# A two-layer hybrid step: norms spread per token and head by GpSimd, modulation sums kept as rows, and one of each token's two expert rows added during the experts

**Profiler page.** One profiled execution on the slowest core, in us unless ns is written; L12 is line 12 of the kernel. 1 busy time (PEld: TensorE's weight loads), 2 busy tenths in 40 slices (PEclk: granted clock), 3 DMA queues, 4 the chain that ended last, 5 costly groups with the idle time before them and its releaser, 6 DMA issues. The chain is left out here.

```text
span 1624.5 us, 32451 instructions
## 1 busy us (share of the span) xinstructions
PE 1436.1 (88%) x12863; PEld 1160.0 (71%) x12863; DVE 1151.1 (71%) x1501; ACT 738.2 (45%) x1130; POOL 264.7 (16%) x278
## 2 busy tenths in 40 slices
PE   4679999799999998889999997688999999999981
PEld 1446667799999997566666666577788888888860
DVE  1149973699777736586777787663788988888974
ACT  3112323532323233452452452243677877777862
POOL 4331110422222220111101101012010111110111
PEclk8789998899999988999999998797999999999995
DMA  9696652387766412201011010044989999999983
GB/s 327 206 354 209 214 191 52 111 273 244 242 198 223 158 44 80 72 21 44 28 30 44 8 45 4 21 160 153 380 341 403 364 365 363 367 385 392 367 290 142
DMA packets 157419, 321.47 MB, mean 198 GB/s; under 512 B 13155, under 2 KB 104629, under 8 KB 151157
## 3 DMA queue, kind: packets, MB, share of 16 engines
q1 hardware_dynamic: 129590, 200.79, 34.4%
q0 software_dynamic: 26416, 114.28, 20.4%
q10 hardware_dynamic: 1296, 4.72, 0.7%
HBM read 298.63 MB, written 24.25 MB: 199 GB/s over the span
## 5 line engine op out<-in xcount | busy, mean ns | idle before, releaser
L3240 DVE TENSOR_TENSOR gate_up_low<-expert_gate_up,gate_up_high 128x1408 fp32r<-128x1408 f32 x107 | 168.8, 1621 | 22.0 <-ACT gate_up_high L3164 21.5
L3064 PE MATMUL banks<-gate_up_high,gathered_split 128*128 128x512 f32 (+1 forms) x432 | 166.7, 386 | 7.6 <-issue 4.0
L3066 PE MATMUL banks<-gate_up_high,gathered_split 128*128 128x512 f32 (+1 forms) x432 | 163.8, 379 | 0.0
L3065 PE MATMUL banks<-gate_up_low,gathered_split 128*128 128x512 f32 (+1 forms) x432 | 163.1, 378 | 0.0
L3164 ACT ACTIVATE gate_up_high<-expert_gate_up 128x1408 fp32r<-128x1408 f32 x107 | 143.9, 1374 | 28.4 <-PE banks L3066 18.7
L3236 DVE TENSOR_TENSOR down_low<-front,down_high 128x1024 fp32r<-128x1024 f32 x99 | 119.0, 1221 | 52.2 <-ACT down_high L3157 52.1
L3157 ACT ACTIVATE down_high<-front 128x1024 fp32r<-128x1024 f32 x99 | 102.4, 1052 | 78.2 <-PE banks L3066 61.3
L1368 DVE SCALAR_TENSOR_TENSOR mod_sums<-next_mod_w,silu_cond,mod_sums 128x2048 f32<-128x2048 f32 x48 | 125.5, 2661 | 2.0 <-DMA mod_sums<-in_mod_b 2.0
L1217 PE MATMUL banks<-ffn_in_high,gate_up_w_high 128*128 128x384 f32 x352 | 119.3, 339 | 4.6 <-DVE ffn_in_low L1349 4.6
L1219 PE MATMUL banks<-ffn_in_high,gate_up_w_low 128*128 128x384 f32 x352 | 119.0, 338 | 0.0
L1218 PE MATMUL banks<-ffn_in_low,gate_up_w_high 128*128 128x384 f32 x352 | 118.9, 338 | 0.0
(11 more groups left out here) (464 smaller groups left out, 3281.2 us busy)
## 6 DMA issues: line engine op xcount, KB each, us to landing
front<-in_moe_w_down POOLq DMA_DIRECT2D x99, 512.0 KB, 5.7
expert_gate_up<-in_moe_w_up SPq DMA_DIRECT2D x57, 704.0 KB, 8.6
expert_gate_up<-in_moe_w_gate SPq DMA_DIRECT2D x57, 704.0 KB, 9.4
next_mod_w<-in_mod_w POOLq DMA_DIRECT2D x24, 1024.0 KB, 5.2
late_w<-in_mod_w POOLq DMA_DIRECT2D x16, 1024.0 KB, 5.4
mixed_by_channel<-in_moe_w_up SPq DMA_DIRECT2D x19, 704.0 KB, 9.7
mixed_by_channel<-in_moe_w_gate SPq DMA_DIRECT2D x19, 704.0 KB, 8.9
front<-in_ffn_w_gate SPq DMA_DIRECT2D x22, 512.0 KB, 6.2
```

Of the source, the lines that this page charges most:

```text
L3064: nc.tensor.matmul(out, a[0], b[0], start=first, stop=False)
L3065: nc.tensor.matmul(out, a[0], b[1], start=False, stop=False)
L3066: return nc.tensor.matmul(out, a[1], b[0], start=False, stop=last)
L3240: v.tensor_tensor(WL[:, u % SPLIT, :], raw[u % RAW], WH[:, u % SPLIT, :], ALU.subtract).then_inc(low, 1)
```

**Timings so far.**

| what | us |
|---|---|
| median of 3 runs (lowest, highest) | 1624.6 (1623.58, 1625.85) |
| the profiled execution, its span | 1626.19, 1624.5 |
| PE / DVE / ACT / POOL busy in the span | 1436.1 / 1151.1 / 738.2 / 264.7 |
| attention's last pair, from the first partition sum to the stage's last copy | 230.6 to 257.9 |
| end of the dense FFN, from the first partition sum to the start of layer 1 | 586.8 to 621.7 |
| one pair of the scan, from one reciprocal of the output norm to the next | 808.72 to 870.96 |
| the finish, from the first gather's issue to the last row of the output norm | 1595.77 to 1621.26 |

**Reference program.**

```python
def adaln(cond, w, b):
    m = jax.nn.silu(cond) @ w + b            # 6 rows of 1024: shift, scale, gate, twice
    return jnp.split(m[:, None, :], 6, axis=-1)
def modulate(x, g, shift, scale):
    return rmsnorm(x, g) * (1.0 + scale) + shift
# rwkv7_bidir, per head of 64 channels
    kk = kk * lax.rsqrt(jnp.sum(kk * kk, axis=-1, keepdims=True) + L2_EPS)
    ...
    var = jnp.mean(jnp.square(o - mu), axis=-1, keepdims=True)
    o = ((o - mu) * lax.rsqrt(var + GN_EPS)).reshape(b, n, RWKV_DIM) * gn_w + gn_b
# each layer
    x = x + g1 * mixer(modulate(x, norm_mix, sh1, sc1))
    x = x + g2 * ffn(modulate(x, norm_ffn, sh2, sc2))     # odd layer: sum of 2 experts' rows, weighed
# end
    y = rmsnorm(x, norm_final)
```

**Modification.** Sums of the modulation: each of the six rows is summed by four matmuls that write 32 partitions each (`row_sums`), copied, and either transposed (shift, scale) or, for the gates, stored to memory and read back to all partitions in the stage that follows. In the dense FFN these sums come before the transposes of the tokens. The bias rows of attention are all moved by GpSimd in the Fourier stage, behind two late weight loads. Scan: the norms are taken as six numbers per partition (token on the partition, three tiles and two heads), spread to 128x384 by a GpSimd copy, and transposed back by TensorE. The product of scores and values moves from behind the inversion to its third level. Experts and finish: the lower-numbered of a token's two rows is gathered and added in the last item; the finish has the other one, and norms tile by tile.

```diff
+def row_sums(R, ones, sums, bank, col):
+
+    for c in range(2):
+        for h in range(2):
+            q = 2 * c + h
+            mm = R.nc.tensor.matmul(bank[32 * q:32 * q + 32, :], ones[:, 0:32], sums[:, c, col + h * BANK:col + (h + 1) * BANK], start=True, stop=True)
+    return mm
+
+
+def turned_rows(R, rows, bank):
+
+    for i in range(4):
+        mm = R.nc.tensor.transpose(bank[:, i * P:(i + 1) * P], rows[:, i * P:(i + 1) * P], R.ident[:, :])
+    return mm
+
+
+def columns_of(bank, h):
+
+    return bank.rearrange("p (i c h x) -> p i c h x", i=4, c=2, h=2)[:, :, :, h, 0]
+
+
+def gate_rows_out(R, sp, rows, which, stored):
+
+    sp.dma_start(R.gate_rows[which].rearrange("(q n) -> q n", q=4), rows[0:P:32, :]).then_inc(stored, 16)
+
+
+def gate_rows_in(R, sp, to, which, landed):
+
+    sp.dma_start(to[:, :, :], R.gate_rows[which].rearrange("(c n) -> c n", c=2).partition_broadcast(P)).then_inc(landed, 16)
...
-                pool.wait_ge(R.mod_loaded[KT - 1], 16)
-                spread(pool)
...
-                bias_rows(R, pool, range(10, ROWS * ROWS))
-                for u in range(EARLY_SUMS // 4 + 2):
+                late_load(R, pool, 0)
+                late_load(R, pool, 1)
+                bias_rows(R, pool, range(ROWS * ROWS))
+                for u in range(2, EARLY_SUMS // 4 + 2):
...
+                for which, place in ((0, 0), (1, 3)):
+                    sp.wait_ge(rows_copied, place + 1)
+                    gate_rows_out(R, sp, rows[:, place, :], which, gates_stored)
+                sp.wait_ge(gates_stored, 32)
+                gate_rows_in(R, sp, R.mix_gate, 0, R.gates_in)
+                gate_rows_in(R, sp, R.ffn_gate, 1, R.gates_in)
...
-                def columns(i, half):
-
-                    for k in range(4 * half, 4 * half + 4):
-                        for c in range(2):
-                            at, col = (i * KT + k) * 2 + c, (1 + i) * D + k * P
-                            mm = nc.tensor.matmul(R.B[7][:, at:at + 1], A[:, c, col:col + P], ones[:, 0:1], start=True, stop=True)
-                    mm.then_inc(late_cols, 1)
-
-                def gate_row(i):
-                    col, c, _, _ = gates[i]
-                    if i >= 2:
-                        pe.wait_ge(gates_copied, i - 1)
-                    nc.tensor.matmul(R.B[5 + i % 2][:, :], ones[:, :], A[:, c, col:col + BANK], start=True, stop=True).then_inc(gate_summed, 1)
-
                 def modulate(slot):
 
                     if slot == 0:
                         pe.wait_ge(set_ones, 1)
-                        pe.wait_ge(R.late_done, 4 * KT)
+                        pe.wait_ge(R.late_done, 8 * KT)
                         pe.wait_ge(dve_done, dve_at(f"v.{LAST}"))
-                    if slot == 6:
-                        pe.wait_ge(R.late_done, 8 * KT)
-                    if slot in (0, 1):
-                        columns(0, slot)
-                    elif slot < 6:
-                        gate_row(slot - 2)
-                    elif slot < 8:
-                        columns(1, slot - 6)
-                    else:
-                        gate_row(slot - 4)
+                        for i in range(3):
+                            row_sums(R, ones, A, R.B[5 + i], i * D).then_inc(late_summed, 1)
+                    elif slot == 4:
+                        pe.wait_ge(rows_copied, 1)
+                        row_sums(R, ones, A, R.B[5], 3 * D).then_inc(late_summed, 1)
+                    elif slot == 5:
+                        pe.wait_ge(rows_copied, 3)
+                        for i in (1, 2):
+                            mm = turned_rows(R, rows[:, i, :], R.B[5 + i])
+                        mm.then_inc(late_turned, 1)
...
+                for i, name in enumerate(("shift1", "scale1", "mix_gate", "ffn_gate")):
+                    pe.wait_ge(gated, i + 1)
+                    row_sums(R, ones, A, R.B[i], (3, 4, 2, 5)[i] * D).then_inc(summed, sums_inc(name))
+                for i, name in enumerate(("shift0", "scale0")):
+                    pe.wait_ge(first_rows, i + 1)
+                    turned_rows(R, rows[i], R.B[6 + i]).then_inc(summed, sums_inc(f"turned_{name}"))
...
-                pe.wait_ge(R.mod_columns, 1)
-                columns(1)
-                pe.wait_ge(ht_even, KT // 2)
-                pe.wait_ge(ht_odd, KT // 2)
-                for i, (col, c, _, _) in enumerate(gates):
-                    if i == 7:
-                        pe.wait_ge(gate_even, 1)
-                    nc.tensor.matmul(R.B[gate_bank[i]][:, :], ones[:, :], A[:, c, col:col + BANK], start=True, stop=True).then_inc(summed, sums_inc(f"gate{i}"))
+                pe.wait_ge(ht_odd, 1)
+                turned_rows(R, rows[2], R.B[6])
+                turned_rows(R, rows[3], R.B[1]).then_inc(summed, sums_inc("turned1"))
...
+                        nc.scalar.activation(rows[t], R.B[6 + t][:, :], ACT.Copy).then_inc(first_rows, 1)
...
+                for i, name in enumerate(("shift1", "scale1", "mix_gate", "ffn_gate")):
+                    dve.wait_ge(summed, sums_at(name))
+                    nc.vector.tensor_copy(rows[2 + i], R.B[i][:, :]).then_inc(other_rows, 1)
...
+                sp.wait_ge(other_rows, 4)
+                for n in range(2):
+                    gate_rows_out(R, sp, rows[4 + n], 2 + n, R.next_gates_stored)
+                sp.wait_ge(R.next_gates_stored, 32)
+                sp.wait_ge(gated, 6)
+                gate_rows_in(R, sp, R.mix_gate, 2, R.next_gates_in)
+                gate_rows_in(R, sp, R.ffn_gate, 3, R.next_gates_in)
...
+                def heads(done, by_token, channels, event):
+                    pool.wait_ge(dve_done, dve_at(done))
+                    nc.gpsimd.tensor_copy(channels[:, :].rearrange("p (h n) -> p h n", n=HD), by_token[:, :].unsqueeze(2).broadcast_to([P, 2 * TT, HD]))\
+                        .then_inc(pool_done, pool_inc(event))
...
-                    nc.tensor.matmul(B[lora_bank("norm", j)][:, 0:TOK], halves[:, :], sq[:, :], start=True, stop=True).then_inc(pe_done, pe_inc(f"norm.{j}"))
+                    head_sums(B[lora_bank("norm", j)]).then_inc(pe_done, pe_inc(f"norm.{j}"))
+
+                def head_sums(bank):
+
+                    for t in tiles:
+                        mm = nc.tensor.matmul(bank[:, 2 * t:2 * t + 2], sq[:, t * P:(t + 1) * P], halves[:, 0:P:HD], start=True, stop=True)
+                    return mm
+
+                def spread(bank, by_token):
+
+                    for t in tiles:
+                        mm = nc.tensor.transpose(bank[:, t * P:(t + 1) * P], by_token[:, t * P:(t + 1) * P], R.ident[:, :])
+                    return mm
+
+                def key_norms(j):
+
+                    pe.wait_ge(pool_done, pool_at(f"heads.{j}"))
+                    spread(B[lora_bank("norm", j)], by_head).then_inc(pe_done, pe_inc(f"spread.{j}"))
+
+                def out_norms(j):
+
+                    pe.wait_ge(pool_done, pool_at(f"heads2.{j}"))
+                    spread(B[5], by_head2).then_inc(pe_done, pe_inc(f"spread2.{j}"))
...
+                def mixed_values(j):
+
+                    pe.wait_ge(dve_done, dve_at(f"bonus.{j}"))
+                    pe.wait_ge(act_done, act_at(f"tm2b.{j}"))
+                    if j < LAST:
+                        pe.wait_ge(act_done, act_at(f"gate.{j + 1}"))
                     for t in tiles:
-                        pe.wait_ge(dve_done, dve_at(f"up{NL - 1}_{t}.{j}"))
                         for q in range(4):
                             for cp in range(2):
-                                mm = nc.tensor.matmul(B[t][HALVES[cp], q * HD:(q + 1) * HD], BT[HALVES[cp], t, q, :], TM[HALVES[cp], t, 6, HALVES[q % 2]],
+                                mm = nc.tensor.matmul(value_place(t)[HALVES[cp], q * HD:(q + 1) * HD], BT[HALVES[cp], t, q, :], TM[HALVES[cp], t, 6, HALVES[q % 2]],
                                                       start=True, stop=True)
                         mm.then_inc(pe_done, pe_inc(f"bv{t}.{j}"))
-                    for t in tiles:
+
+                def products(j):
...
+                        if s == 2 and j:
+                            pe.wait_ge(dve_done, dve_at(f"s1_3.{j}"))
+                            out_norms(j - 1)
...
+                            if s == 2:
+                                pe.wait_ge(dve_done, dve_at(f"kk.{j + 1}"))
...
-                def key_norm(j, half):
+                def key_norm(j):
                     dve.wait_ge(act_done, act_at(f"root.{j}"))
-                    cols = slice(half * TOK // 2, (half + 1) * TOK // 2)
-                    i = v.reciprocal(rn[:, cols], rn[:, cols])
-                    if half:
-                        i.then_inc(dve_done, dve_inc(f"rn.{j}"))
+                    v.reciprocal(rn[:, :], rn[:, :]).then_inc(dve_done, dve_inc(f"rn.{j}"))
 
                 def keys(j):
-                    dve.wait_ge(dve_done, dve_at(f"rn.{j}"))
```

(143 more changed lines are left out.)

149 lines of the change are left out of this document (91 added, 58 removed).

**Forecast.** Every stage ends in a barrier, so only shortening a stage's last chain counts. Terms of minus 17, 8, 18 and 7 us sum to minus 50 us; with about 1 us added for ordering rows, 1575 us, range 1558 to 1594.

**After the run.** Run time went down by 1.6%.

The changed kernel takes 1600.76 us (median of 4 runs, 1595.14 to 1601.67), the kernel before 1624.43 us in the same comparison: a ratio of 0.9841, 95% interval 0.9821 to 0.9860. The prediction was 1575 us, 1558 to 1594. The profiled execution took 1599.98 us, with a span of 1598.3 us.

A forecast was written before the change was run, and what follows sets the result against it.

The forecast's parts named there:

- 3 us for each pair of the scan, minus 18 us: Scan: smaller reciprocals, slightly faster levels and the earlier value product save 3 us a pair, 18 us in all.
- The end of the FFN, minus 17 us: End of the dense FFN: sums moved into TensorE's wait for the norm, eight transposes left behind; 17 us saved.
- The case for slower: FFN end and scan: 24 row sums run serially, 27 us, and GpSimd copies slow each pair; 1635 us, chance 0.03.
- 4 us more for each pair of the scan: Scan: GpSimd copies and their round trips add 4 us to each pair, part of the 1635 us case, chance 0.03.
- Attention's end, minus 8 us: Attention's last pair: column and gate sums between tiles replaced by sums and transposes of about 5 us; 8 us saved.
- The finish, minus 7 us: Finish: three of twelve VectorE passes, one ScalarE pass and half of the gathers leave; 7 us saved.
- the lower rows: End of the experts: gathering and adding each token's lower-numbered row fits in VectorE's idle end.
- The ordering of the rows, plus 1 us: Experts: ordering the rows adds about 1 us.

**Why the prediction was wrong.**

**The main cause of what was measured.** 50 us less were predicted (1575 us), 24 us less were measured (1600.8 against 1624.4 us). The gain comes from the end of the dense FFN, and the reworked scan adds nothing. With only that end put back as before, the changed kernel took 1626.1 us, against 1625.7 us of the kernel before (ratio 0.9991, 0.9975 to 1.0006); with only that end changed, the kernel before fell to 1607.5 us (0.9899, 0.9864 to 0.9934). The stretch fell from 38.1 to 17.1 us in the changed kernel and to 19.9 us in the other. With the old scan put back the changed kernel took 1599.2 us, no more than the 1600.8 us with the new one. Alone, the end of the FFN is worth 18.6 us by the medians and between 11 and 22 us by the interval; by the difference of the two kernels that have the rest it is worth 24 to 25 us. How much of that spread is chance is open.

**The step that failed: 3 us for each pair of the scan, minus 18 us.** The scan's two reciprocals were to shrink by 28 us of VectorE's work. The prediction saw that VectorE would wait for TensorE behind the chain of states, and still took 3 us a pair for the levels of the block inversion and the earlier product of scores and values, a price for which it had no row. In the changed kernel, the 12.6 us taken from the norm of the keys stand against 11.0 us of new waits for TensorE in the levels, and the 14.3 us taken from the output norm against 15.9 us of new waits behind the chain. Putting the product of scores and values back alone left the changed kernel at 1601.7 us against 1600.8 us. Shrinking both reciprocals in the kernel before, with nothing moved (this leaves out the norm of the keys and the inverse of the output norm), took some 22 us of VectorE's work out of the 302.2 us from the first to the last bonus and shortened them by 3.3 us, and the whole kernel not at all (1627.2 against 1626.1 us). These two waits together grew from 14.0 to 34.3 us there, and to 40.9 us in the changed kernel. TensorE's own work explains the one behind the chain: from the last state update of a pair its products keep it busy until just ahead of VectorE's next sum. In the kernel before:

```profile
808.33 0.47 DVE L2479 SCALAR_TENSOR_TENSOR states<-states,chunk_decay,banks 128x64 f32<-128x64 f32 x2 [0.62 <-PE banks L2083]
808.72 2.55 DVE L2448 RECIPROCAL out_norm<-out_norm 128x384 f32<-128x384 f32 x1
...
812.48 0.28 PE L2106 MATMUL banks<-decay_before_and_to,states 64*64 64x64 f32 x3
813.08 0.55 DVE L2523 TENSOR_TENSOR scan_out<-scan_out,banks 128x384 f32<-128x384 f32 x1
```

After:

```profile
782.31 0.47 DVE L2591 SCALAR_TENSOR_TENSOR states<-states,chunk_decay,banks 128x64 f32<-128x64 f32 x2
...
787.13 0.22 PE L2215 MATMUL banks<-decay_before_and_to,states 64*64 64x64 f32 x2
787.40 0.55 DVE L2636 TENSOR_TENSOR scan_out<-scan_out,banks 128x384 f32<-128x384 f32 x1 [3.49 <-PE banks L2215]
```

The sum came 4.75 us after the start of the last update before, with the reciprocal of 2.5 us in between, and 5.09 us after it in the changed kernel, with 3.49 us of idle time. This was to be read ahead of time: the first pair has no earlier pair to finish, and VectorE sat idle for 3.99 us there (the prediction gave it the sum over all pairs, 4.9 us), about what the later pairs filled with 4.35 us of output norm:

```profile
746.41 0.47 DVE L2479 SCALAR_TENSOR_TENSOR states<-states,chunk_decay,banks 128x64 f32<-128x64 f32 x2 [0.62 <-PE banks L2083]
750.88 0.56 DVE L2523 TENSOR_TENSOR scan_out<-scan_out,banks 128x384 f32<-128x384 f32 x1 [3.99 <-PE banks L2106]
```

**A second loss shows behind the scan.** Up to the dispatch of rows, VectorE's work is the same in all kernels (37.8 us), and the stretch takes 66.1 to 68.7 us in the four kernels with the old scan, 70.2 to 72.1 us in the four with the new one. In the trace after, the granted clock of this stretch was 0.77 where it was 0.81, and TensorE's 266 matmuls were busy for 60.0 in place of 56.2 us. So the 1 us by which scan and last pair got shorter in this trace (344.5 against 345.5 us) was more than paid back. With one trace of each kernel the two groups lie 1.5 us apart, less than the 2.6 us within the first, and the clock alone doesn't order them: the kernel with only the end of the FFN changed was granted 0.77 too and took 68.7 us. Why the clock is lower behind the new scan is not settled.

**The end of the FFN, minus 17 us, was right in its mechanism.** The sums did fit in the wait for the norm, and the measured term is 18.2 to 21 us. The argument was that matmuls into different groups of columns overlap. 24 of them took 5.36 us, 0.22 us each, at a granted clock of 1.00. Of the eight gate sums before, the last four ran one per 0.86 us on the whole array, also at 1.00; each loads its weights twice, 0.43 us apart:

```profile
618.81 0.19 PEld L1282 LDWEIGHTS banks<-mod_sums,sum_ones 128*128 128x128 f32 x1 [0.24 <-issue]
619.24 0.19 PEld L1282 LDWEIGHTS banks<-mod_sums,sum_ones 128*128 128x128 f32 x1 [0.24 <-issue]
```

The Trainium skill, "TensorE: Matmul & The Clock Gate", Part 3 on packing small matmuls, says that tiles of 32 columns whose outputs lie in different groups of 32 partitions run concurrently; this trace agrees, with 0.86 / 0.22, nearly four times. The case for slower, 24 sums one after another in 27 us, is thereby refuted, as is its other half, 4 us more for each pair of the scan: the scan took 303.3 us where 302.2 us stood.

**Attention's end, minus 8 us, was slightly too much.** Attention gave 6.6 us in the changed kernel, 5.0 us in the one with the old end of the FFN; in all traces it took 181.4 to 184.6 us with the old sums and 176.9 to 178.9 us with the new ones. In the trace after, the sums take 2.78 + 1.06 us and the transposes 1.09 us, 4.9 us where I had 5. Of the 15 us taken away (20.1 us stood there) not all showed, as TensorE now stands idle in that pair: 3.05 us until ScalarE has copied the sums that are to be transposed, and 3.09 and 0.90 us until the softmax is ready.

**The finish, minus 7 us, was right for itself and wrong for its neighbour.** From the first gather's issue to the end of the last norm it fell from 25.5 to 18.6 us. But the lower rows don't fit in VectorE's idle time: the last addition ended at 1575.70 us, and the stage could end only then, 9.8 us from the last expert product to the first gather where 7.7 us stood. From that product to the end, 4.9 us of the 7 were left (36.4 to 31.5 us). The ordering of the rows, plus 1 us, hardly shows: the stretch that holds it took 21.1 us where 20.9 us stood. VectorE's last work of the stage, and then the gathers:

```profile
1573.16 1.27 DVE L3423 SCALAR_TENSOR_TENSOR mix_gate_rows<-mix_gate_rows,shares_by_item,ffn_gate_rows 128x1024 f32<-128x1024 f32 x1
1574.47 1.23 DVE L3426 TENSOR_TENSOR residual<-residual,mix_gate_rows 128x1024 f32<-128x1024 f32 x1
...
1576.64 0.94 POOL L3454 DMA_INDIRECT upper_rows<-expert_rows,rows_by_item  x1 [13.15 <-PEq L3449]
```

**Not priced at all: the bias rows.** Attention's bias rows, before moved in part during the modulation, are all moved in the Fourier stage now. The modulation ended 3.6 us earlier, the Fourier stage took 7.0 us more. GpSimd's queue stood for 14.2 us ahead of the last of sixteen issues, its next issues ended at 72.8 us, and attention's block began 5.3 us later:

```profile
45.07 12.07 POOL L457 DMA_DIRECT2D bias_rows<-in_na_rel_bias  x15
71.37 0.82 POOL L457 DMA_DIRECT2D bias_rows<-in_na_rel_bias  x1 [14.22 <-issue]
72.18 0.60 POOL L279 DMA_DIRECT2D late_w<-in_mod_w  x1
78.05 0.31 POOL L698 MEMSET zero_rows<- 128x256 f32 x1 [5.27 <-POOLq L483]
```

Putting the old order back moved attention's start from 78.1 to 74.3 us, but that kernel took 1603.0 us, so its 3.4 us explain nothing of the miss by themselves. In two other kernels with the new order attention started at 75.5 us, 0.8 us later than before.

**Why attention's end and the finish don't show in the time.** In the trace after, they gave 11.5 us together, and 8.3 us of it are offset by the Fourier stage (3.4 us net), the stretch behind the scan (3.9 us) and attention's output projection (1 us). In the trace of the changed kernel with the old end of the FFN, the slowest of ten executions, they gave 9.8 us, and the Fourier stage (3.2 us net), the projection (0.8 us), the scan (2.3 us), the stretch behind it (4.2 us) and the dispatch (2.5 us) took 13 us. The timed runs of that kernel leave nothing that can be measured. These offsets are read from single traces; putting the bias rows back is the only one that was tried by itself, and it gave nothing, so what takes the rest back stays open.

**What to carry to other kernels.**

A microsecond taken from an engine counts only if the others have nothing due in the same gap: before pricing it, find an iteration in which that work is absent (a first or a last pair) and read what the engine does there instead. Work that an engine does alone ahead of a barrier, as the 19.7 us of sums here, is worth about its whole length in that stretch (18.2 to 21 us in the traces), if it can go into a wait that is already there. When work is moved into an idle tail, add up that tail from the moment at which its inputs are there, not from where the engine falls idle.

**What the runs showed of the hardware that was not expected.**

- After the new scan the following 266 matmuls were busy for 60.0 to 62.8 us, at a granted clock of 0.74 to 0.77; with the old one, 55.9 to 59.0 us at 0.77 to 0.81. With one trace of each kernel, the cause stays open.
- A reciprocal of 128x384 took 2547 ns where a product of the same size took 551 ns. The Trainium skill, "VectorE: DVE Perf Modes", section "First, the fixed hardware budget", says that the reciprocal runs as an iterative divide with a repeat count of 8. What it costs is measured here: 4.6 times a product of the same size.
